# A gated decoder step on eight cores: the last gate's VectorE work over two tiles at once, and the third norm's constant product one tile later

**Profile.** The page is one execution under the profiler, slowest core; times in us unless marked ns, Lnnn a source line. Parts: engine busy times, 40 slices in busy tenths (PEclk is TensorE's granted clock), DMA queues, the critical chain, the costliest instruction groups (busy, mean ns, idle before and its releaser), DMA issues.

```text
span 290.5 us, 6733 instructions; the slowest of 8 cores (287.5 to 290.5 us)
## 1 busy us (share of the span) xinstructions
PE 279.6 (96%) x2646; PEld 272.9 (94%) x2646; DVE 254.6 (88%) x507; ACT 207.5 (71%) x415; POOL 98.1 (34%) x116
## 2 busy tenths in 40 slices
PE   8999999998999999999999999999999999999892
PEld 8999999998998999999999999999998999999791
DVE  2458999999999799999589889999999998885894
ACT  4456789996979844995167893949598668775583
POOL 1082456975590052001154641424433011122000
PEclk9999999999999999999999999999999999999999
DMA  6999999999999999999999999999999999997001
GB/s 152 318 325 324 334 318 336 312 254 336 305 321 345 334 341 332 339 317 339 318 347 320 332 330 330 336 342 311 335 335 333 338 339 332 345 319 283 17 0 74
DMA packets 13711, 87.16 MB, mean 300 GB/s; under 512 B 1648, under 2 KB 2416, under 8 KB 3824
## 3 DMA queue, kind: packets, MB, share of 16 engines
q1 hardware_dynamic: 12528, 84.84, 88.7%
q10 hardware_dynamic: 1152, 1.89, 2.3%
HBM read 85.13 MB, written 1.60 MB: 299 GB/s over the span
## 4 chain that ended last, share of the span: by engine, by line
DVE 37%; DMA 25%; PE 21%; ACT 7%; issue 6%; SPq 2%; POOL 1%; DVEq 0%; POOLq 0%; ACTq 0%
DMA weights_ring<-weights_in 25%; DVE w_lo L1096 14%; DVE acc L1088 11%; PE acc L529 9%; PE acc L554 6%; PE acc L562 3%; ACT w_hi L730 3%; DVE halves L1301 3%; DVE relu L1306 2%; ACT vn L821 2%; DVE a_rows L1106 1%; DVE vsq L1026 1%; PE aux L609 1%; DVE f L1175 1%; DVE rstd L1044 1%
## 5 line engine op out<-in xcount | busy, mean ns | idle before, releaser
L1096 DVE SCALAR_TENSOR_TENSOR w_lo<-weights_ring,w_hi 128x1024 f16<-128x1024 f32 x94 | 116.0, 1269 | 10.0 <-ACT w_hi L730 9.9
L730 ACT ACTIVATE w_hi<-weights_ring 128x1024 fp32r<-128x1024 f32 x94 | 93.9, 1047 | 18.9 <-DMA weights_ring<-weights_in 18.8
L529 PE MATMUL acc<-h,weights_ring 128*128 128x132 f32 (+1 forms) x576 | 67.6, 277 | 0.9 <-DMA weights_ring<-weights_in 0.9
L529 PEld LDWEIGHTS acc<-h,weights_ring 128*128 128x128 f32 x576 | 66.4, 189 | 1.1 <-issue 1.1
L1088 DVE SCALAR_TENSOR_TENSOR acc<-glu,pt,acc 128x128 f32<-128x128 f32 x145 | 38.5, 353 | 0.0
L554 PE MATMUL acc<-f_hl,w_hi 128*128 128x264 f32 x256 | 35.4, 290 | 0.5 <-DVE f L1175 0.5
L554 PE MATMUL acc<-xg_hl,w_hi 128*128 128x264 f32 x224 | 33.9, 293 | 0.3 <-DVE relu L1306 0.3
L554 PEld LDWEIGHTS acc<-f_hl,w_hi 128*128 128x128 f32 x256 | 32.2, 189 | 0.7 <-POOL f_hl L988 0.7
L988 POOL TENSOR_TENSOR f_hl<-f,f_hl 128x264 fp32r<-128x264 f32 x16 | 17.5, 1095 | 36.0 <-ACT f L891 36.0
L554 PEld LDWEIGHTS acc<-xg_hl,w_hi 128*128 128x128 f32 x224 | 28.8, 189 | 0.5 <-DVE relu L1306 0.5
L760 ACT ACTIVATE prod<-glu,pt 128x128 f32<-128x128 f32 x90 | 28.9, 399 | 0.0
(11 more groups left out here) (159 smaller groups left out, 456.0 us busy)
## 6 DMA issues: line engine op xcount, KB each, us to landing
weights_ring<-weights_in SPq DMA_DIRECT2D x77, 1024.0 KB, 18.7
weights_ring<-first_tiles_in SPq DMA_DIRECT2D x4, 512.0 KB, 9.4
v_out<-v_kept SPq DMA_DIRECT2D x1, 792.0 KB, 22.0
x<-x_in SPq DMA_DIRECT2D x2, 324.0 KB, 4.3
wm<-ws_t_in ACTq DMA_DIRECT2D x1, 512.0 KB, 9.6
bs_p<-bs_p_in ACTq DMA_DIRECT2D x1, 512.0 KB, 19.7
y_out<-m SPq DMA_DIRECT2D x1, 264.0 KB, 2.1
y_out<-m ACTq DMA_DIRECT2D x1, 264.0 KB, 2.4
```

What stands on the lines that cost most here:

```text
L529: last = pe.matmul(bank(j, n), w, operand(k), start=k == 0, stop=k == depth - 1)
L730: act.activation(high, raw, ACT.Copy, scale=UP).then_inc(w_hi_done, 1)
L1096: dve.scalar_tensor_tensor(out=lower, in0=raw, scalar=UP, in1=high.bitcast(F32), op0=ALU.mult, op1=ALU.subtract).then_inc(w_lo_done, 1)
```

**Old kernel.**

| | us |
|---|---|
| median of 3 runs | 289.41 (289.27 to 289.62) |
| the profiled execution | 292.31 |
| its slowest core's span (core 0) | 290.5 |
| spans of the eight cores | 287.5 to 290.5 |
| PE busy, weight load busy | 279.6, 272.9 |
| DVE busy | 254.6 |
| ACT busy | 207.5 |
| POOL busy | 98.1 |

**Computes.**

```python
x = x + jnp.square(jax.nn.relu(hf @ w_ff1)) @ w_ff2                            # stages F1, F2
gate = jax.nn.sigmoid(_rmsnorm(x, g_ple) @ w_ple_gate + b_ple_gate)            # norm3, stage G
x = x + gate * (p_l @ w_ple)                                                   # add_embedding
y = _rmsnorm(x, g_final)                                                       # norm4
```

**Change tried.** VectorE's three steps of the gate work on pairs of tiles for tiles 0 to 5: one operation reads two neighbouring PSUM banks (or two rows of `halves`), waits for the second tile of the pair, and signals both. `gate_pair` is new; `gate_input` is left for the native tiles 6 and 7; `add_embedding` takes a count. The order on VectorE is now pair 0, pair 1, add 0 and 1, pair 2, add 2 and 3, input 6, add 4 and 5, input 7, add 6, add 7. ScalarE's order is written out anew: sigmoids 0 to 5, squares and gains of tiles 0 and 1, sigmoid 6, squares and gains of tiles 2 to 5, sigmoid 7. norm3's constant product stands in front of tile 3 of G instead of tile 2.

```diff
-          "norm2": FIRST["F1"] + 3, "norm3": FIRST["G"] + 2}
+          "norm2": FIRST["F1"] + 3, "norm3": FIRST["G"] + 3}
@@ ScalarE
-            for i in range(KD):
+            def sigmoid(i):
                 act.wait_ge(z_done, i + 1)
                 act.activation(z[:, i, :], z[:, i, :], ACT.Sigmoid, bias=col(B_PLE, i)).then_inc(g_done, 1)
-                if i == KD - 1:
-                    act.activation(spare[:, 1:2], eps[:, 0:1], ACT.Sqrt)
-                if i:
-                    if i - 1 < KD - LATE_SQUARES:
-                        act.wait_ge(x3_done, i)
-                        act.activation(sq[:, i - 1, 0:N], x3[:, i - 1, :], ACT.Square).then_inc(sq4_done, 1)
-                    if i < KD - 1:
-                        gain(i - 1)
+
+            def square_and_gain(i):
+                act.wait_ge(x3_done, i + 1)
+                act.activation(sq[:, i, 0:N], x3[:, i, :], ACT.Square).then_inc(sq4_done, 1)
+                gain(i)
+
+            for i in range(4):
+                sigmoid(i)
+            for i in range(4, KD):
+                sigmoid(i)
+                if i % 2:
+                    if i == KD - 1:
+                        act.activation(spare[:, 1:2], eps[:, 0:1], ACT.Sqrt)
+                    else:
+                        square_and_gain(0)
+                        square_and_gain(1)
+                elif i == KD - 2:
+                    for k in range(2, KD - 2):
+                        square_and_gain(k)
@@ VectorE
+            def gate_pair(p):
+                j, tiles = FIRST["G"] + 2 * p, slice(2 * p, 2 * p + 2)
+                done(j + 1)
+                banks = acc[:, bank_of(use_of(j)):bank_of(use_of(j)) + 2, 0:2 * N]
+                if p in G_SPLIT:
+                    rows = two_rows(halves, p)
+                    dve.tensor_reduce(rows, banks.rearrange("p b (s t) -> p b t s", s=2), AX_X, ALU.add).then_inc(g_summed, 1)
+                    dve.wait_ge(g_summed, p - G_SPLIT[0] + 1)
+                    dve.scalar_tensor_tensor(out=z[:, tiles, :], in0=rows, scalar=DOWN, in1=over_tiles(rstd[:, 0:N], 2),
+                                             op0=ALU.mult, op1=ALU.mult).then_inc(z_done, 2)
+                else:
+                    dve.tensor_tensor(z[:, tiles, :], banks[:, :, 0:N], over_tiles(rstd[:, 0:N], 2), ALU.mult).then_inc(z_done, 2)
+
...
-            def add_embedding(i):
-                dve.wait_ge(g_done, i + 1)
+                dve.tensor_tensor(z[:, i, :], bank(j), rstd[:, 0:N], ALU.mult).then_inc(z_done, 1)
+
+            def add_embedding(i, count):
+                tiles = slice(i, i + count)
+                dve.wait_ge(g_done, i + count)
                 dve.wait_ge(pe_done, i // 2 + 1)
...
+                dve.tensor_tensor(t_pe[:, tiles, :], z[:, tiles, :], pe_out[:, tiles, :], ALU.mult).then_inc(t_done, count)
+                dve.wait_ge(t_done, i + count)
+                dve.tensor_tensor(x3[:, tiles, :], x2[:, tiles, :], t_pe[:, tiles, :], ALU.add).then_inc(x3_done, count)
 
             dve.wait_ge(v_stored, 16)
-            gate_input(0)
-            for i in range(1, KD):
-                gate_input(i)
-                add_embedding(i - 1)
+            gate_pair(0)
+            gate_pair(1)
+            add_embedding(0, 2)
+            gate_pair(2)
+            add_embedding(2, 2)
+            gate_input(KD - 2)
+            add_embedding(4, 2)
+            gate_input(KD - 1)
+            add_embedding(KD - 2, 1)
```

More of the change, by code:

```diff
@@ L1338, in gate_input @@
                 done(j)
[L1339 to L1345, removed]
-            def add_embedding(i):
-                dve.wait_ge(g_done, i + 1)
+                dve.tensor_tensor(z[:, i, :], bank(j), rstd[:, 0:N], ALU.mult).then_inc(z_done, 1)
+            def add_embedding(i, count):
+                tiles = slice(i, i + count)
+                dve.wait_ge(g_done, i + count)
                 dve.wait_ge(pe_done, i // 2 + 1)
-                dve.tensor_tensor(t_pe[:, i, :], z[:, i, :], pe_out[:, i, :], ALU.mult).then_inc(t_done, 1)
-                dve.wait_ge(t_done, i + 1)
-                dve.tensor_tensor(x3[:, i, :], x2[:, i, :], t_pe[:, i, :], ALU.add).then_inc(x3_done, 1)
+                dve.tensor_tensor(t_pe[:, tiles, :], z[:, tiles, :], pe_out[:, tiles, :], ALU.mult).then_inc(t_done, count)
+                dve.wait_ge(t_done, i + count)
+                dve.tensor_tensor(x3[:, tiles, :], x2[:, tiles, :], t_pe[:, tiles, :], ALU.add).then_inc(x3_done, count)
             dve.wait_ge(v_stored, 16)
-            gate_input(0)
-            for i in range(1, KD):
-                gate_input(i)
-                add_embedding(i - 1)
+            gate_pair(0)
[7 more added lines that the diff above has]
+            add_embedding(KD - 2, 1)
             def late_square(i):
@@ L1362, in late_square @@
                 dve.tensor_tensor(sq[:, i, 0:N], x3[:, i, :], x3[:, i, :], ALU.mult).then_inc(sq4_late_done, 1)
-            add_embedding(KD - 1)
+            add_embedding(KD - 1, 1)
             late_square(KD - 1)
```

**Outcome.** Change in run time: +0.25%.

The changed kernel is slower by a quarter of a per cent: the ratio of its time to that of before, both run side by side, is 1.0025 with a 95% interval of 1.0015 to 1.0036. On a time of 289.46 us that is +0.7 us, between +0.4 and +1.0. The plain medians of ten runs each, 290.38 us and 289.46 us, lie 0.92 apart. The prediction was 290.3 against 289.41, +0.9.

What follows compares the result with a forecast made beforehand. No single engine bounds the kernel; TensorE, VectorE and ScalarE reach G's end within half a microsecond. Sigmoid 7 +1.06, tail -0.08 gives +0.98 on balanced cores; with I about 0.1, +0.9 on 289.41 gives 290.3, range 290.0 to 290.7.

Steps and rivals of the forecast that it cites:

- The kind of core that counts: Claim that the slowest core in the timed runs is most likely balanced, with I near 0.
- The step from cores to the time: 1.81 us lies around the span; median 289.41 means a span of about 287.6, as balanced cores show; +0.9 taken.
- balanced cores: Cores where norm3's constant product directly follows G's first pair on TensorE, I being 0; late ones idle there.
- Part 1, norm3: norm3's product moved before G's tile 3: balanced cores' constant product 1.50 later, reciprocal 0.49 later; late cores' TensorE 1.49 earlier.
- I: TensorE's idle time before norm3's constant product in G, from when the next product could issue: 1.49 core 0, 0 core 3.
- The cover by the low halves: VectorE's making of low halves of weights before norm3's reciprocal hides 1.01 of the constant product's 1.50 delay.
- Part 2, the pairs: VectorE's gate over two tiles: operation 0.42, reduction 0.70, dependent start 0.03 behind; savings count only if VectorE sets the end.
- Part 3, the added wait: In G, VectorE's third pair waits for tile 5: 0.8 us on core 3, none on core 0; ScalarE queues behind.
- Part 4, ScalarE's block: Fifteen ScalarE instructions from sigmoid 4 to sigmoid 7 take 3.96; sigmoid 7 1.06 later on core 3, -0.29 with tail on core 0.
- The late rival: Slowest core has I above 0.98: tile 2 fills TensorE's idle time, ScalarE returns all but 0.29; 289.1, chance 0.17.
- The balanced core: Core with I of 0: sigmoid 7 1.06 later, 0.08 saved in the tail, +0.98 in all.

Runs made afterwards that it cites:

- the delayed pair of kernels: Kernel before and changed kernel, each with two extra ScalarE squarings of six tiles ahead of F2's last tile; ratios against the kernel before 1.0048 and 1.0062.
- the delayed kernel: Changed kernel with two extra ScalarE squarings of six tiles, results unused, ahead of F2's last tile; ratio 1.0062 (1.0047 to 1.0078) against the kernel before.

**Why the prediction was right, and where it was off.**

**The kind of core that counts.** The step from cores to the time was borne out. In the nine timed runs of the changed kernel that count, the time is 1.69 to 1.78 above the slowest core's span, close to the 1.81 taken, and its profile shows eight balanced cores. What kind of core was the slowest in the runs that weren't profiled isn't recorded; their spans are. Had the profiled execution's slowest core been taken for the kernel, the forecast would have been 289.1, the wrong way.

**Part 1, norm3.** The prediction has core 3's "constant product at 269.88, directly behind the pair: I is 0". That was wrong by 0.15. With tile 2 in that place TensorE goes on at S + 3.57, so the 3.72 of core 3 already held 0.15 of waiting for the sum; the product starts 0.25 behind the sum's end there (269.33 + 0.30) and 0.26 on core 0, which did wait. Tile 2 starts 0.15 sooner than forecast and takes 1.54 until the constant product, not 1.50. The constant product is therefore 1.39 later than before, not 1.50; the reciprocal follows it by 0.88 instead of 0.92, and so is 0.34 later instead of 0.49. Tile 5 ends 0.13 earlier than forecast. The cover by the low halves was as described: VectorE now waits 0.26 for the root.

**Part 2, the pairs.** Durations were right (0.43 and 0.70 against 0.42 and 0.70). The handover was not: the prediction let a dependent operation start 0.03 behind its producer. Over two tiles it starts 0.10 behind (273.81 + 0.70 to 274.61), and the first pair 1.07 behind the reciprocal (272.39 to 273.46) instead of 1.01.

By the fixed cost per instruction in the Trainium skill, "VectorE: DVE Perf Modes", section "The TRN2 errata — SBUF-src ops pay a fixed extra latency per instruction", eleven instructions fewer were worth an estimated 1.7 us of VectorE. The two profiles, of different cores, have 254.6 and 253.2 us of VectorE busy, 1.4 less, which is near it. Nothing of it reached the end, where VectorE waits 0.51, 0.45 and 1.11 for others.

**Part 3, the added wait.** Shown by its row: 0.51 or 0.52 on every core, forecast 0.8. Of the difference 0.13 is tile 5, which ends earlier, and 0.06 is VectorE, which arrives later: the handovers and the first pair add 0.21, the earlier reciprocal takes 0.15 back. The last 0.08 is a matter of counting, as the row counts from the end of VectorE's operation before and the forecast from the point where an independent one could start. That the wait delays ScalarE was right; taking the pair apart gave back 0.68.

**Part 4, ScalarE's block.** Fifteen instructions forecast at 3.96, measured 281.61 - 277.72 = 3.89. Together: sigmoid 7 was forecast 1.06 later and is 0.96 later; tile 5 -0.13, the reduction's step +0.08, the hand to ScalarE +0.02, the block -0.07. That the sum is nearer than some of its terms is luck: they had different signs. The tail gains 0.08 by keeping clear of GpSimd's square (281.00 to 281.41, the product at 282.03), as forecast: 2.37 from sigmoid 7 to the last reciprocal instead of 2.45.

**The late rival.** Its mechanism holds, its size doesn't: -0.29 was forecast for a late core, and the delayed pair of kernels gives -0.05. The term that failed is the handover: from the first pair to sigmoid 4 the forecast has 3.41, the delayed kernel 278.08 - 274.43 = 3.65, and with 0.05 at the reciprocal (273.37 to 274.43, 1.06 instead of 1.01) that is 0.29, of which the block returned 0.06.

The balanced core was forecast at +0.98 and is at +0.88. The forecast of +0.9 for the time, with an I of 0.1 that was chosen, lies above the measured +0.7 and inside its interval of +0.4 to +1.0. Whether some of the runs' slowest cores were partly late, which would explain the rest, wasn't shown.

**What to carry to other kernels.**

Merging two small operations into one makes the first wait for the second's input, and all that is queued behind it; the price is read from the engine that consumes the result, not from the one that got cheaper. When an engine's order is written by hand, ask of its last dependent instruction what stands ahead of it that nobody waits for yet: here the places of a few squares and gains were worth more than eleven saved instructions. And before a forecast is made from the slowest core of one profile, compare that execution's time with the median: if they differ by more than the change can bring, forecast for the other kind of core.

**What was unexpected of the hardware.**

VectorE's dependent steps over two tiles began 0.10 us behind the end of their producer, those over one tile 0.03; with the same producer, the reciprocal, it was 1.07 against 1.01 from start to start. No run here separates what makes the difference.

VectorE and GpSimd held each other up in the tail, and always in the same way. A VectorE product or add that started 0.08 to 0.27 behind the start of GpSimd's square of tile 6 always ended 0.14 to 0.16 behind the end of that square, in six kernels on all eight cores: a product that started 0.09 behind took 0.47 instead of 0.30 (281.38, with the square from 281.29 to 281.70), an add that started 0.26 behind took 0.38. One that started 0.34 to 0.36 behind took its usual 0.30. The other way round, the square took 0.46 to 0.50 instead of 0.41 where a VectorE product had started 0.06 to 0.11 ahead of it, and ended 0.26 or 0.27 behind that product. "SBUF — State Buffer", section "Who interferes with whom", in the Trainium skill, says that a VectorE instruction with two SBUF inputs contends with a GpSimd instruction that reads SBUF, and calls the shared ports an exclusive lock. These rows agree: whichever came second ended a fixed time behind the first. The profile's GpSimd spans are called rough, but these repeat within 0.02. In this tail such an encounter lengthens VectorE's operation by up to 0.17, and which kernel has it depends on a few tenths elsewhere.
